# Hyena's long convolution by three classes of time steps, with sums on VectorE and GpSimd

## The diff under test

The odd time steps (class A), the steps 2 past a multiple of 4 (B) and the multiples of 4 (C) are transformed apart, each with its own smaller table: 16, 4 and 8 blocks a round each way. Units of the spectrum come in pairs, t and t + 4, whose inputs are a sum and a difference of the same two parts. VectorE makes these sums (`dve_even` and `dve_pair`) and the products with H, GpSimd makes most of the sums that the inverse reads (`pool`), and ScalarE copies class C out of PSUM. The order of TensorE alternates parts of a round's forward with the inverse of the round before. The tables loaded become 1.8 MB each way, where they were 4 MB each way. The transposes that bring the time steps to partitions read their columns at steps of 2 and 4.

The diff, cut to its core; the lines removed from `HyenaFold` are those printed above, and are left out.

```diff
+UNITS = [("C", 0), ("B", 0), ("A", 0), ("A", 2), ("C", 1), ("B", 1), ("A", 1), ("A", 3), ("ctx", 0)]
...
-        FOLDS = {5: (0,), 6: (1,), 7: (2,), 8: (3,), 9: (4, 5), 10: (6, 7)}
+        FOLDS = {5: (0,), 6: (1,), 7: (2,), 9: (3, 4), 10: (5,)}
+        TIMES = [(1, 2), (257, 2), (2, 4), (0, 4), (512, 2), (768, 2), (513, 4), (515, 4)]
...
-                        src = s.y[c % 2][:, t * P + t // NL:t * P + t // NL + P]
+                        start, step = TIMES[t] if t < NL else (1025, 1)
+                        src = s.y[c % 2][:, start:start + 127 * step + 1:step]
...
-        class HyenaFold:
+        class HyenaSplit:
...
+            PAIRS = (0, 2, 1, 3)
...
+                sp.dma_start(s.rest[:, 512:2816], I["split_fwd"][:, 1280:3584]).then_inc(s.fl[2], 16)
+                sp.dma_start(s.inv, I["split_inv"]).then_inc(s.il, 16)
                 for r in range(1, 4):
+                    for n, t in enumerate(s.PAIRS):
+                        sp.wait_ge(s.av, 4 * (r - 1) + n + 1)
+                        for kt in (t, t + 4):
+                            sp.dma_start(s.H[:, kt], specD[r, kt]).then_inc(s.hl[kt], 16)
+                    sp.wait_ge(s.cx, 2 * r)
+                    sp.dma_start(s.H[:, 8], specD[r, 8]).then_inc(s.hl[8], 16)
                 w = I["even_w_out"][0].rearrange("(h k p) n -> h p k n", h=2, p=P)
                 sp.wait_ge(s.ye, 10)
                 sp.dma_start(at(s.wts[0], 4, D), w[0]).then_inc(s.wo, 16)
...
+            def pe_forward(s, pe, r, lo, hi):
                 cs = slice(r % 2 * 256, r % 2 * 256 + 256)
+                for f in range(lo, hi):
+                    n, (k, t) = 9 * r + f, UNITS[f]
                     if n >= 4:
+                        s.wait_bank(pe, n - 4)
                     if r == 0:
+                        pe.wait_ge(s.cl if k == "ctx" else s.fl[min(f // 2, 1) + (f > 2)], 16)
                     for q in range(2):
                         out = PS[:, n % 4, q * 256:q * 256 + 256]
+                        if k == "ctx":
                             m = pe.matmul(out, s.ctx[:, q, :], s.hv[:, NL, cs], start=True, stop=True)
+                            continue
+                        steps = {"A": (4 * q, 4 * q + 1), "B": (2 + 4 * q,), "C": (3, 7)}[k]
+                        for a, ts in enumerate(steps):
+                            m = pe.matmul(out, s.tab[k, t][:, a, q, :], s.hv[:, ts, cs],
+                                          start=a == 0, stop=a == len(steps) - 1)
                     m.then_inc(s.uf, 1)
...
             def pe_inverse(s, pe, r):
                 for j in range(5):
                     n = 5 * r + j
                     if n >= 4:
                         pe.wait_ge(s.ye, n - 3)
+                    if n == 0:
+                        pe.wait_ge(s.il, 16)
                     for q in range(1 if j == 4 else 2):
                         out = PS[:, 4 + n % 4, q * 256:q * 256 + 256]
+                        if j < 2:
+                            for i, t in enumerate(s.PAIRS):
+                                if j == 0 and q == 0:
+                                    pe.wait_ge(s.ga, 4 * r + i + 1)
+                                m = pe.matmul(out, s.invA[:, t, q, j * P:j * P + P], s.GA[r][:, t, q, :],
+                                              start=i == 0, stop=i == 3)
+                        elif j == 2:
+                            for t in range(2):
+                                if q == 0:
+                                    pe.wait_ge(s.g4, 4 * r + 2 * t + 2)
+                                m = pe.matmul(out, s.invB[:, t, q, :], s.GB[r][:, t, q, :], start=t == 0, stop=t == 1)
+                        elif j == 3:
+                            for i in range(4):
+                                m = pe.matmul(out, s.invC[:, i // 2, i % 2, q * P:q * P + P], s.GC[r][:, i // 2, i % 2, :],
+                                              start=i == 0, stop=i == 3)
+                        else:
+                            pe.wait_ge(s.cx, 2 * r + 2)
                             for i in range(2):
+                                m = pe.matmul(out, s.ctx[:, i, :], s.GX[r][:, i, :], start=i == 0, stop=i == 1)
                     m.then_inc(s.yf, 1)
+            def pe_out(s, pe, half, ct):
+                n, r = 2 * half + ct, half
+                ch = slice(ct * P, ct * P + P)
+                bank = [PS[:, 4 + n % 2 * 2 + q, :] for q in range(2)]
+                if n == 0:
+                    pe.wait_ge(s.ye, 10)
+                if n >= 2:
+                    pe.wait_ge(s.oe, n - 1)
+                for q in range(2):
+                    for i, t in enumerate(s.PAIRS):
+                        if q == 0 and ct == 0:
+                            pe.wait_ge(s.ga, 8 + 4 * half + i + 1)
+                        pe.matmul(bank[q][:, 0:256], s.GA[r][:, t, q, ch], s.invA[:, t, q, :], start=i == 0, stop=i == 3)
+                pe.wait_ge(s.g4, 8 + 4 * half + 4)
+                for q in range(2):
+                    for t in range(2):
+                        pe.matmul(bank[q][:, 256:384], s.GB[r][:, t, q, ch], s.invB[:, t, q, :], start=t == 0, stop=t == 1)
+                for a in range(2):
+                    for i in range(4):
+                        m = pe.matmul(bank[a][:, 384:512], s.GC[r][:, i // 2, i % 2, ch],
+                                      s.invC[:, i // 2, i % 2, a * P:a * P + P], start=i == 0, stop=i == 3)
+                m.then_inc(s.of, 1)
...
+            def pe(s, pe):
+                pe.wait_ge(s.fd, 3)
+                pe.wait_ge(s.fa, 3)
+                s.pe_forward(pe, 0, 0, 9)
+                s.pe_forward(pe, 1, 0, 7)
+                s.pe_inverse(pe, 0)
+                s.pe_forward(pe, 1, 7, 9)
+                pe.wait_ge(s.ye, 5)
+                s.pe_forward(pe, 2, 0, 7)
+                s.pe_inverse(pe, 1)
+                s.pe_forward(pe, 2, 7, 9)
+                pe.wait_ge(s.ye, 10)
+                s.pe_forward(pe, 3, 0, 7)
                 for ct in range(2):
+                    s.pe_out(pe, 0, ct)
+                s.pe_forward(pe, 3, 7, 9)
+                s.pe_out_ctx(pe, 0)
+                s.pe_out_ctx(pe, 1)
+                for ct in range(2):
+                    s.pe_out(pe, 1, ct)
+                    s.pe_out_ctx(pe, 2 + ct)
...
             def act(s, act, ch):
+                for r in range(4):
+                    for t in range(2):
+                        n = 2 * r + t
+                        act.wait_ge(s.uf, 9 * r + 4 * t + 1)
+                        if n >= 2:
+                            act.wait_ge(s.ev, 2 * (n - 1))
+                        act.copy(s.cc[t].rearrange("p q c -> p (q c)"), PS[:, (9 * r + 4 * t) % 4, :]).then_inc(s.cp, 1)
                 for n in range(4):
...
+            def dve_even(s, dve, r, t):
+                n = 2 * r + t
+                dve.wait_ge(s.uf, 9 * r + 4 * t + 2)
+                dve.wait_ge(s.cp, n + 1)
+                if r:
+                    dve.wait_ge(s.xv, 8 * r)
+                b = s.unit(4 * t + 1, r)
+                dve.tensor_tensor(s.E[t], s.cc[t], b, ALU.add).then_inc(s.ev, 1)
+                dve.tensor_tensor(s.E[t + 2], s.cc[t], b, ALU.subtract).then_inc(s.ev, 1)
+            def dve_first_part(s, dve, n):
+                if n >= 2:
+                    dve.wait_ge(s.gev, n - 1)
+                dve.wait_ge(s.av, n + 1)
+                dve.tensor_tensor(s.R[n % 2][:, :, 0, :], s.pa[:, :, 0, :], s.pa[:, :, 1, :], ALU.add).then_inc(s.qv, 1)
+            def dve_pair(s, dve, r, i, last):
+                t, n = s.PAIRS[i], 4 * r + i
+                f = (2, 3, 6, 7)[i]
+                dve.wait_ge(s.uf, 9 * r + f + 1)
+                dve.wait_ge(s.ev, 4 * r + 2 * (t % 2) + 2)
+                a, X = s.unit(f, r), s.X[n % 2]
+                if n >= 2:
+                    dve.wait_ge(s.av, n - 1)
+                dve.tensor_tensor(X[:, 0], s.E[t], a, ALU.add).then_inc(s.xv, 1)
+                dve.tensor_tensor(X[:, 1], s.E[t], a, ALU.subtract).then_inc(s.xv, 1)
+                if last is not None:
+                    s.dve_first_part(dve, last)
+                for kt in (t, t + 4):
                     dve.wait_ge(s.hl[kt], 16 * (r + 1))
+                H = s.H[:, t:t + 5:4]
+                dve.wait_ge(s.xv, 8 * r + 2 * i + 2)
+                if n >= 2:
+                    dve.wait_ge(s.pq, n - 1)
+                dve.tensor_tensor(s.pb[n % 2], s.swapped_pair(X), H, ALU.mult).then_inc(s.bv, 1)
+                if n:
+                    dve.wait_ge(s.qv, n)
+                dve.tensor_tensor(s.pa, X, H, ALU.mult).then_inc(s.av, 1)
+            def dve_ctx(s, dve, ch, r):
+                ps, G = s.unit(8, r), s.GX[r % 2]
+                A, B = s.X[0][:, 0], s.X[0][:, 1]
+                dve.wait_ge(s.uf, 9 * r + 9)
+                dve.wait_ge(s.hl[8], 16 * (r + 1))
+                dve.wait_ge(s.av, 4 * r + 3)
+                dve.tensor_tensor(A, ps, s.H[:, 8], ALU.mult)
```

(205 more changed lines are left out.)

61 lines of the change are left out of this document (18 added, 43 removed).

## The program it belongs to

```python
def bidir_long_conv(u, h_fwd, h_bwd, d):
    L = u.shape[1]
    k = jnp.concatenate([h_fwd, jnp.zeros_like(h_fwd[:1]), jnp.flip(h_bwd[1:], axis=0)], axis=0)
    y = jnp.fft.irfft(jnp.fft.rfft(u, n=2 * L, axis=1) * jnp.fft.rfft(k, axis=0)[None], n=2 * L, axis=1)[:, :L]
    return y + u * d

def hyena(v, gates, filt, d):
    z = v
    for o in range(HYENA_ORDER):
        z = gates[o] * bidir_long_conv(z, filt[:, o, 0], filt[:, o, 1], d[o].astype(F32))
    return z
```

## Where the time went without the edit

| | before |
|---|---|
| time, median of 3 runs | 4,357.78 us (4,355.21 to 4,358.12) |
| span of the profiled execution | 4,354.6 us |
| TensorE busy, share of the span | 4,170.5 us, 96% |
| VectorE busy | 1,236.9 us, 28% |
| ScalarE busy | 676.0 us, 16% |
| GpSimd busy | 311.9 us, 7% |
| mean granted TensorE clock | 0.982 of full speed |

### Profiler output for the unedited kernel

The page is one execution under the profiler, slowest core; times in us unless marked ns, Lnnn a source line. Parts: engine busy times, 40 slices in busy tenths (PEclk is TensorE's granted clock), DMA queues, the critical chain, the costliest instruction groups (busy, mean ns, idle before and its releaser), DMA issues. The chain is left out here.

```text
span 4354.6 us, 61891 instructions
## 1 busy us (share of the span) xinstructions
PE 4170.5 (96%) x26988; PEld 3637.5 (84%) x26988; DVE 1236.9 (28%) x3018; ACT 676.0 (16%) x1669; POOL 311.9 (7%) x299
## 2 busy tenths in 40 slices
PE   8999999999979999999998999999959999999996
PEld 4777776784469999999997888888449999999995
DVE  6334463543630000000003453253560000000003
ACT  0122221001410101101013211111321011111011
POOL 0000000001330000000003000000340000000002
PEclk9999999999989999999999999999979999999998
DMA  8410011312258878787775100101327777777775
GB/s 332 153 31 27 22 29 42 121 46 107 102 230 301 303 286 311 280 298 273 279 276 206 46 30 25 35 26 66 131 101 272 281 275 276 280 272 280 280 274 215
DMA packets 147575, 785.94 MB, mean 180 GB/s; under 512 B 14888, under 2 KB 51400, under 8 KB 101354
## 3 DMA queue, kind: packets, MB, share of 16 engines
q1 hardware_dynamic: 138090, 748.43, 46.0%
q0 software_dynamic: 9216, 33.56, 3.6%
HBM read 725.75 MB, written 56.20 MB: 180 GB/s over the span
## 5 line engine op out<-in xcount | busy, mean ns | idle before, releaser
L2044 PE MATMUL PS<-arena 128*128 128x144 f32 x11264 | 1442.0, 287 | 6.5 <-ACT arena L2079 6.5
L2044 PEld LDWEIGHTS PS<-arena 128*128 128x128 f32 x11264 | 1407.3, 191 | 7.3 <-ACT arena L2079 7.3
L2027 PE MATMUL PS<-arena 128*128 128x144 f32 x5632 | 743.0, 286 | 0.0
L2027 PEld LDWEIGHTS PS<-arena 128*128 128x128 f32 x5632 | 711.4, 190 | 2.9 <-issue 2.9
L2136 DVE TENSOR_TENSOR arena<-PS,arena 128x144 f32<-128x144 f32 x352 | 108.4, 308 | 1994.7 <-ACT arena L2103 1994.7
L2103 ACT ACTIVATE arena<-PS 128x144 f32<-128x144 f32 x352 | 102.5, 291 | 1709.3 <-PE PS L2044 1709.3
L1631 PE MATMUL PS<-arena 128*128 128x512 f32 x576 | 261.1, 604 | 5.4 <-PEq L2910 4.9
L2490 PE MATMUL PS<-arena 128*128 128x256 f32 x1152 | 253.2, 380 | 1.7 <-ACT arena L2706 1.7
L2537 PE MATMUL PS<-arena 128*128 128x256 f32 x1152 | 254.4, 379 | 0.0
L2490 PEld LDWEIGHTS PS<-arena 128*128 128x128 f32 x1152 | 218.3, 191 | 31.9 <-issue 2.8
L2537 PEld LDWEIGHTS PS<-arena 128*128 128x128 f32 x1152 | 216.5, 190 | 28.1
(11 more groups left out here) (344 smaller groups left out, 3426.5 us busy)
## 6 DMA issues: line engine op xcount, KB each, us to landing
arena<-expert_panels SPq DMA_DIRECT2D x352, 1536.0 KB
arena<-ada_w SPq DMA_DIRECT2D x6, 4096.0 KB, 16.8
arena<-ada_w SPq DMA_DIRECT2D x12, 2048.0 KB, 11.3
arena<-odd_w_in SPq DMA_DIRECT2D x16, 1024.0 KB, 5.8
arena<-hgrn_w SPq DMA_DIRECT2D x20, 512.0 KB, 4.0
arena<-filter_spectra SPq DMA_DIRECT2D x36, 256.0 KB, 2.7
mid_rows<-arena SPq DMA_DIRECT2D x18, 512.0 KB, 2.9
filter_spectra<-arena SPq DMA_DIRECT2D x16, 512.0 KB, 4.1
```

Of the source, the lines that this page charges most:

```text
L2027: m = pe.matmul(PS[:, m_ // 3, m_ % 3 * SLOTS:m_ % 3 * SLOTS + SLOTS], s.w2[n % RING][:, m_ * P:(m_ + 1) * P], s.hid[:, f, :], start=f == ...
L2044: m = pe.matmul(PS[:, 6 + n % 2, q * 256:q * 256 + SLOTS], s.w13[n % RING][:, q, k, :], s.xs[e % 2][:, k, :], start=k == 0, stop=k == KD - 1)
```

## Measured

The edit saved 1.6% of the run time.

| | before | after |
|---|---|---|
| time, median | 4,356.69 us (4,355.21 to 4,358.12) | 4,288.53 us (4,286.40 to 4,290.90) |
| ratio, 95% interval | | 0.9844 (0.9831 to 0.9856) |
| span of the profiled execution | 4,354.6 us | 4,286.7 us |
| stage: first forward matmul to first matmul of the next stage | 811.8 to 1,044.6: 232.8 us | 811.1 to 974.3: 163.2 us |
| mean granted TensorE clock | 0.982 | 0.976 |

The kernel is faster by 68.2 us. The stage alone is shorter by 69.6 us; ahead of it the kernel wins 0.7 us and behind it loses 2.4 us, whose cause stays open.

A forecast was written before the change was run, and what follows sets the result against it. TensorE's 222.5 us of latent matmuls bound the stage before, VectorE after: 116 us of work, 29 of GpSimd interference and 15 at the end make 160 us for 231, so 4,287 us, between 4,262 and 4,322.

The forecast's parts named there:

- TensorE's blocks: Latent matmuls of forward, inverse and output loops: 64 blocks become 28, taking their 222.5 us to about 102 us.
- VectorE's own work: VectorE in the stage: 22.5 us a round, 90 us for four, plus 26 us of inverse and output products: 116 us.
- the rest: VectorE's inverse and output products in the stage, put at 26 us by estimate.
- The turns with GpSimd: VectorE operations reading two SBUF operands slow down beside GpSimd; overlapped by half to two thirds, this adds 25 to 33 us.
- twelve wide operations of a round: VectorE operations with two SBUF operands, twelve per round, 50 us in all, slowed where they overlap GpSimd.
- The end of the stage: Last round's closing chain of GpSimd sums, matmuls and output products: 15 us outside the other terms.
- The strongest way to be slower: TensorE, starved by waits, gets its lower clock: 110 us become 220, stage 245 us, kernel 4,372 us; slower at all: 0.03.
- The sum: Stage total: 116 + 29 + 15 = 160 us, in place of 231 us with the context matmuls.

## Review

### Why the prediction was right

Predicted were 4,287 us, and the kernel took 4,288.53 us. The mechanism was right; that the time came out within 2 us is luck, since the terms of the sum were off by 3 to 4 us each and their misses cancel.

**The main cause: TensorE's blocks.** The kernel is faster because TensorE issues 28 blocks a round each way in place of 64, so that it no longer sets the time of this stage. The prediction took the 222.5 us of latent matmuls for the path of the stage and expected 102 us of them to stay, 110 us with those of the context, with VectorE as the next limit. Measured, the stage went from 232.8 to 163.2 us, TensorE's busy time in it from 227.9 to 119.8 us, and the whole kernel from 4,356.69 to 4,288.53 us. That it is the block count was shown: with each latent matmul issued twice, in the same order and with the same loads, the kernel took 4,340.37 us and TensorE was busy for 203.6 of the stage's 212.2 us. With the new classes and sums but the order of before it took 4,294.25 us; so the interleaving carries about 5 of the 70 us.

**VectorE's own work** was put at 116 us: 90 us for 18 operations 512 wide and eight 1,024 wide in each of four rounds, at durations from the profile's rows, and 26 us by estimate for the rest. (Its prices make 22.2 us a round, not the 22.5 that it wrote, so 89 us.) With GpSimd's sums cut to one column, VectorE was busy for 115.4 us with the same 180 operations, of which about 4 us belong to the convolution ahead of the first sums: about 112 us. The step holds, but two misses meet in it. The durations of the operations that it counted add up to 88.2 us, and those of the rest to 33.9 us, not 26. And neighbours overlap by a little (a product that takes 1.22 us starts 1.14 us ahead of the next), so that the busy time is 10.6 us less than all durations added.

**The turns with GpSimd** were put at 25 to 33 us, from one row in which a two-input operation took 1,463 ns beside GpSimd and 750 ns elsewhere, so that about twelve wide operations of a round, 50 us in all, would double in time for half to two thirds of them. That row is a mean of three: one of 0.69 us ahead of GpSimd's first operation, and two of 2.37 and 1.32 us beside it. The turns cost VectorE 147.4 - 115.4 = 32.0 us, and the stage 31.2 us. The size was right by luck, its make-up only in part. The twelve wide operations of a round gave 17.1 us, a third of their 50: (1,395 - 1,221) x 16 and (1,884 - 1,218) x 16 ns on the products, (916 - 685) x 16 ns on the first sums. The other 14.9 us lie in narrow sums and gate products, which the prediction didn't count: a context sum 256 wide took 1,483 ns, six sums of the inverse 1,031 ns at the mean in place of 425. An operation that has to wait for the other engine's sum waits as long when it is narrow.

The Trainium skill, in "SBUF — State Buffer", section "Who interferes with whom", says that a VectorE instruction with two SBUF inputs contends with a GpSimd instruction that reads SBUF. The Trainium skill adds in "SBUF — State Buffer", section "SBUF: two separate sides", that whichever of the two starts first gets the shared port pair for its whole instruction while the other blocks. The trace agrees for these operations: a product that takes 1.22 us alone took 2.29 us behind a GpSimd sum, and the next GpSimd sum 2.25 us behind that product, where one beside PSUM operations took 1.26 us. One operation of the kernel before fits less well: the one of 2.37 us above ended 1.2 us ahead of the end, as the profile has it, of the 5.4 us GpSimd operation that it had started behind; why stays open.

**GpSimd** was put at 75 us beside VectorE and was busy for 107.7 us: it waits for turns too (1.26 us for a sum that had none, 1.70 us at the mean of 64). It was still not the limit by itself. Moved to VectorE, its sums cost 40.6 us of busy time there, but the kernel took only 10 us more than the changed one, 4,298.50 us, since the turns went away. The prediction didn't see how little GpSimd's part is worth: with these sums on VectorE the change still won 58 to 60 us, where it won 68 with GpSimd.

**The end of the stage** was put at 15 us outside the other terms. VectorE is idle for 163.2 - 147.4 = 15.8 us of the stage; 9.9 us of that are the last round's chain of GpSimd sums, matmuls and copies in front of its output products, and 1.8 us lie behind the last of these.

**The strongest way to be slower** was a TensorE that is granted its lower level because it waits, so that its work is twice as long and on the path. In part it happened. Behind waits of about 7 us for VectorE the context matmuls of the inverse took 673 ns at the mean, against 379 ns in the run with each latent matmul doubled, where TensorE had not waited. The granted clock was 0.50, the lower level of 1.2 GHz, from 868 to 872 us, where the first four of them lie, and 0.87 over the stage. TensorE was busy for 119.8 us, not 110. But those matmuls were hidden behind VectorE, which waits for none of them in the trace. Only in the last chain do slow matmuls show: ten instructions behind a wait of 11 us took 3.99 us at a granted clock of 0.60, where 0.217 us each would be 2.2 us.

**The sum** came out at 160 us for the stage's 231; measured on the same work, from the first forward matmul to the last output product, it is 161.4 us. VectorE's own work was about 112 us and not 116, the turns 32 and not 29, and what lies outside them (14 us of idle time and the 4 us of convolution) 18 and not 15.

### What to carry to other kernels

When work is cut on the engine that limits a stage, count the next engine's operations one by one with durations from rows, since that count is the new time: here about 112 us plus the 32 us by which GpSimd slowed it. Before giving sums to GpSimd, ask which inputs both engines read: sums that cost VectorE 40.6 us saved 8.9 us of the stage, because they made VectorE's operations with two SBUF inputs wait. Operations with one input in PSUM ran free beside them here (684 ns at 512 wide, 686 with GpSimd's sums one column wide), so those are the ones to place next to GpSimd's work.

### What the runs showed of the hardware that was not expected

A narrow operation waits for its turn as long as a wide one. The timeline view of the changed kernel shows the end of a round, same columns as above:

```profile
837.90 0.68 DVE L1553 TENSOR_TENSOR arena<-PS,arena 128x512 f32<-128x512 f32 x1
838.50 0.67 DVE L1554 TENSOR_TENSOR arena<-PS,arena 128x512 f32<-128x512 f32 x1
839.10 0.68 DVE L1521 TENSOR_TENSOR arena<-arena 128x512 f32<-128x512 f32 x1
839.70 1.48 DVE L1558 TENSOR_TENSOR arena<-arena 128x256 f32<-128x256 f32 x1
841.10 1.48 DVE L1559 TENSOR_TENSOR arena<-arena 128x256 f32<-128x256 f32 x1
842.72 0.69 DVE L1513 TENSOR_TENSOR arena<-arena,PS 128x512 f32<-128x512 f32 x1
```

A 256-wide sum, 0.42 us for a like one when GpSimd's sums were one column wide, takes 1.48 us, 1.06 us more, as the products did (2.29 in place of 1.22 us); the PSUM operations around it keep their 0.68 us.

GpSimd waits as well, however narrow its own operation is. With its sums one column wide, the timeline view shows:

```profile
822.88 1.22 DVE L1542 TENSOR_TENSOR arena<-arena 128x1024 f32<-128x1024 f32 x1
823.04 1.11 POOL L1638 TENSOR_TENSOR arena<-arena 128x2 f32<-128x2 f32 x1 [1.82 <-DVE arena L1521]
824.02 1.22 DVE L1545 TENSOR_TENSOR arena<-arena 128x1024 f32<-128x1024 f32 x1
824.11 1.18 POOL L1641 TENSOR_TENSOR arena<-arena 128x2 f32<-128x2 f32 x1
825.15 0.68 DVE L1513 TENSOR_TENSOR arena<-arena,PS 128x512 f32<-128x512 f32 x1
825.25 0.19 POOL L1635 TENSOR_TENSOR arena<-arena 128x2 f32<-128x2 f32 x1
```

A sum of one column in each of two rows takes 0.19 us beside a PSUM operation, where one of 256 columns takes 1.26 us; behind a product it takes 1.11 to 1.18 us. The 37.2 us of all 64 sums, 0.58 us each, are mostly such waits, and they cost VectorE next to nothing: its products keep their 1.22 us.

The transposes with strided sources cost almost nothing: their 72 weight loads on TensorE took 208 ns at the median in place of 141 ns, but the first forward matmul came at 811.1 to 812.4 us in the five traces with them, and at 811.8 us before.
